# Query projection of a product-key expert layer: two of eight tiles from tokens not yet normed, row by row together

### Which function is being tuned?

```python
def rmsnorm(x, w):
    y = xf * lax.rsqrt(jnp.mean(xf * xf, axis=-1, keepdims=True) + EPS)
    return (y * w.astype(jnp.float32)).astype(x.dtype)
...
        h = h + m                                     # m: the mixers' output, mix @ w_out
        h = h + peer(rmsnorm(h, norm2_w[l]), peer_wq[l], peer_k1[l], peer_k2[l], peer_u[l], peer_v[l])
...
def peer(xn, w_q, sub_k1, sub_k2, u, v):
    q = (t @ w_q).astype(jnp.float32).reshape(n_tok, PEER_HEADS, 2, PEER_QDIM // 2)
    s1 = jnp.einsum('thd,kd->thk', q[:, :, 0], sub_k1.astype(jnp.float32))
    s2 = jnp.einsum('thd,kd->thk', q[:, :, 1], sub_k2.astype(jnp.float32))
    v1, i1 = lax.top_k(s1, PEER_TOPK)
    v2, i2 = lax.top_k(s2, PEER_TOPK)
```

### Which lines change?

Query tiles 28 and 29 (`N_RAW` to `N_SPLIT` - 1) are both multiplied out of the tokens not yet normed, feature row by feature row together; `part_done` counts a feature row once both tiles have used it. Tiles 30 to 35 stay products of high and low parts. The tiles that `split_q` copies inside ScalarE's norm, ahead of squares 4 and 6, are now 30 and 31 (before: 29 and 30); that behind the norm is 32, and it comes after the copies of `xh` (before: 31, ahead of them). The copy of tile 28's result stood after the fifth `xh`, and now those of tiles 28 and 29 stand after all eight.

```diff
+N_RAW = N_FEAT + KT
+N_SPLIT = N_RAW + 2
...
-            def project_raw(n):
-
+            for n in range(N_RAW, N_SPLIT):
                 pe.wait_ge(ring_loaded[n % 4], 16 * (n // 4 + 1))
                 wait_proj_evacuated(pe, n)
-                for k in range(KT):
-                    pe.wait_ge(raw_ready, KT + k + 1)
+            for k in range(KT):
+                pe.wait_ge(raw_ready, KT + k + 1)
+                for n in range(N_RAW, N_SPLIT):
                     for x in range(2):
                         mm = pe.matmul(bank[2 * (n % 2) + x][:, 0:PHALF], ring[:, n % 4, k * P:(k + 1) * P],
                                        xn[:, k, META + x * PHALF:META + (x + 1) * PHALF], start=(k == 0), stop=(k == KT - 1))
-                    mm.then_inc(part_done if k < KT - 1 else proj_done, 1)
-
-            project_raw(N_FEAT + KT)
+                    if k == KT - 1:
+                        mm.then_inc(proj_done, 1)
+                    elif n == N_SPLIT - 1:
+                        mm.then_inc(part_done, 1)
...
-            for n in range(N_FEAT + KT + 1, N_PROJ):
-                pe.wait_ge(qlo_ready, n - N_FEAT - KT)
+            for n in range(N_SPLIT, N_PROJ):
+                pe.wait_ge(qlo_ready, n - N_SPLIT + 1)
                 wait_proj_evacuated(pe, n)
-                split_product(2 * (n % 2), n % NU, n == N_FEAT + KT + 1).then_inc(proj_done, 1)
+                split_product(2 * (n % 2), n % NU, n == N_SPLIT).then_inc(proj_done, 1)
...
             def weighted(k):
                 if k == 4:
                     act.wait_ge(x_added, KT)
-                    split_q(N_FEAT + KT + 1)
+                    split_q(N_SPLIT)
                 if k == 6:
-                    split_q(N_FEAT + KT + 2)
+                    split_q(N_SPLIT + 1)
                 act.wait_ge(proj_dve, k + 1)
...
             norm(2, weighted, weight_row)
-            split_q(N_FEAT + KT + 3)
             for k in range(KT):
                 act.wait_ge(normed, norm_base[2] + k + 1)
                 act.activation(xh[:, k, :], xn[:, k, META:T], ACT.Copy).then_inc(xh_ready, 1)
-                if k == 4:
-                    from_pair(N_FEAT + KT, qh[:, 0, :], half=PHALF)
+            for n in range(N_RAW, N_SPLIT):
+                from_pair(n, qh[:, n - N_RAW, :], half=PHALF)
+            split_q(N_SPLIT + 2)
...
-            dve.wait_ge(proj_act, N_FEAT + 1)
-            dve.tensor_tensor(qh[:, 0, :], qh[:, 0, :], sq[:, 0, META:T], ALU.mult).then_inc(proj_dve, 1)
+            for hh in range(N_SPLIT - N_RAW):
+                dve.wait_ge(proj_act, N_FEAT + hh + 1)
+                dve.tensor_tensor(qh[:, hh, :], qh[:, hh, :], sq[:, 0, META:T], ALU.mult).then_inc(proj_dve, 1)
...
-            for n in range(N_FEAT + KT + 1, N_PROJ):
-                pool.wait_ge(qhi_ready, n - N_FEAT - KT)
-                if n == N_FEAT + KT + 3:
-                    pool.wait_ge(xl_ready, KT)
+            for n in range(N_SPLIT, N_PROJ):
+                pool.wait_ge(qhi_ready, n - N_SPLIT + 1)
                 pool.tensor_tensor(usp[:, n % NU, 1, :], ring[:, n % 4, :], usp[:, n % NU, 0, :].bitcast(F32), ALU.subtract
                                    ).then_inc(qlo_ready, 1)
```

More of the change, by code:

```diff
@@ L1080, in project_raw @@
                                        xn[:, k, META + x * PHALF:META + (x + 1) * PHALF], start=(k == 0), stop=(k == KT - 1))
-                    mm.then_inc(part_done if k < KT - 1 else proj_done, 1)
-            project_raw(N_FEAT + KT)
+                    if k == KT - 1:
+                        mm.then_inc(proj_done, 1)
+                    elif n == N_SPLIT - 1:
+                        mm.then_inc(part_done, 1)
             def first_scores(hh):
                 pe.wait_ge(proj_act, N_FEAT + hh + 1)
-                pe.wait_ge(proj_dve, KT + 1)
+                pe.wait_ge(proj_dve, KT + min(hh, 1) + 1)
                 if hh >= 2:
@@ L1093, in first_scores @@
                 mm.then_inc(head_scored, 1)
-            for n in range(N_FEAT + KT + 1, N_PROJ):
-                pe.wait_ge(qlo_ready, n - N_FEAT - KT)
+            for n in range(N_SPLIT, N_PROJ):
+                pe.wait_ge(qlo_ready, n - N_SPLIT + 1)
                 wait_proj_evacuated(pe, n)
-                split_product(2 * (n % 2), n % NU, n == N_FEAT + KT + 1).then_inc(proj_done, 1)
-                if n == N_FEAT + KT + 1:
+                split_product(2 * (n % 2), n % NU, n == N_SPLIT).then_inc(proj_done, 1)
+                if n == N_SPLIT:
                     pe.wait_ge(hsm_keys_loaded, 32)
-                if n >= N_FEAT + KT + 2:
-                    first_scores(n - N_FEAT - KT - 2)
+                first_scores(n - N_SPLIT)
             first_scores(PH - 2)
@@ L1455, in _ @@
                     split_q(n + 3)
-                if n >= N_FEAT + KT + 2:
-                    copy_head(n - N_FEAT - KT - 2)
+                copy_head(n - N_SPLIT)
             def gelu(n, j, round_=None):
@@ L1981, in _ @@
                 else:
-                    dve.wait_ge(proj_done, N_FEAT + KT + 1)
+                    dve.wait_ge(proj_done, N_SPLIT)
                 dve.tensor_tensor(xn[:, k, META:T], xn[:, k, META:T], sq[:, 0, META:T], ALU.mult).then_inc(normed, 1)
```

### What did one profiled run look like?

The page is one execution under the profiler, slowest core; times in us unless marked ns, Lnnn a source line. Parts: engine busy times, 40 slices in busy tenths (PEclk is TensorE's granted clock), DMA queues, the critical chain, the costliest instruction groups (busy, mean ns, idle before and its releaser), DMA issues.

```text
span 1930.1 us, 27624 instructions
## 1 busy us (share of the span) xinstructions
PE 1904.3 (99%) x10369; PEld 1711.3 (89%) x10369; DVE 1193.0 (62%) x2251; ACT 608.6 (32%) x926; POOL 1054.9 (55%) x683
## 2 busy tenths in 40 slices
PE   8999999999999999999999999999999999999997
PEld 4688778789999999999999999999999999999996
DVE  4656136678977877884343331134777777777776
ACT  3412133333333332423233332233333333333333
POOL 0000002223687868888888888846566666666311
PEclk9999998999999999999999999999999999999999
DMA  4495130333355545555555557788999999999971
GB/s 159 141 337 198 44 114 2 125 107 110 117 123 132 121 127 129 126 131 131 128 123 124 126 130 186 168 238 298 318 324 326 328 326 330 317 332 327 331 261 51
DMA packets 237279, 365.11 MB, mean 189 GB/s; under 512 B 87777, under 2 KB 178418, under 8 KB 236530
## 3 DMA queue, kind: packets, MB, share of 16 engines
q1 hardware_dynamic: 163570, 294.40, 45.9%
q0 software_dynamic: 72448, 67.41, 16.9%
q10 hardware_dynamic: 1152, 1.84, 0.3%
HBM read 290.17 MB, written 73.38 MB: 188 GB/s over the span
## 4 chain that ended last, share of the span: by engine, by line
PE 96%; DVE 3%; ACT 0%; issue 0%; DMA 0%; SPq 0%; DVEq 0%; ACTq 0%
PE bank L1123 32%; PE bank L1210 32%; PE bank L1132 10%; PE bank L618 8%; PE bank L1067 2%; PE bank L1038 1%; PE bank L993 1%; PE bank L636 1%; PE bank L1114 1%; PE bank L981 1%; PE bank L725 1%; PE bank L1167 1%; PE bank L629 0%; PE bank L970 0%; DVE xn L1588 0%; PE bank L950 0%
## 5 line engine op out<-in xcount | busy, mean ns | idle before, releaser
L2227 POOL DMA_INDIRECT gates_scratch<-gate_val,gate_at x384 | 643.9, 1677 | 138.1 <-issue 115.5
L1210 PE MATMUL bank<-W,vsp 128*128 128x448 f32 x3072 | 623.1, 366 | 0.0
L1210 PEld LDWEIGHTS bank<-W,vsp 128*128 128x128 f32 x3072 | 577.4, 188 | 45.1
L1123 PE MATMUL bank<-xh,usp 128*128 128x448 f32 x2048 | 594.0, 366 | 0.0
L1123 PEld LDWEIGHTS bank<-xh,usp 128*128 128x128 f32 x2048 | 385.2, 188 | 30.0 <-issue 0.2
L1123 PE MATMUL bank<-xl,usp 128*128 128x448 f32 x1024 | 374.4, 366 | 0.0
L2000 DVE TENSOR_TENSOR usp<-ring,usp 128x1024 fp32r<-128x1024 f32 x120 | 144.5, 1221 | 329.0 <-ACT usp L1441 328.7
L2110 DVE TENSOR_TENSOR vsp<-ring,vsp 128x1024 fp32r<-128x1024 f32 x128 | 156.9, 1226 | 180.0 <-ACT vsp L1528 180.0
L2246 POOL DMA_INDIRECT picked<-in_v,row_index x128 | 149.1, 1165 | 186.0 <-DVE acc L2129 162.9
L2253 POOL DMA_INDIRECT hid_b<-own_hidden_scratch,hid_index x128 | 189.2, 1479 | 59.0 <-issue 38.7
L1123 PEld LDWEIGHTS bank<-xl,usp 128*128 128x128 f32 x1024 | 192.7, 188 | 14.0
(11 more groups left out here) (336 smaller groups left out, 1718.7 us busy)
## 6 DMA issues: line engine op xcount, KB each, us to landing
ring<-in_u SPq DMA_DIRECT2D x128, 512.0 KB, 3.5
ring<-in_v SPq DMA_DIRECT2D x128, 512.0 KB, 5.5
hidden_scratch<-gl SPq DMA_DIRECT2D x128, 224.0 KB, 2.0
xn<-hidden_scratch SPq DMA_DIRECT2D x128, 224.0 KB, 5.9
G<-gates_scratch SPq DMA_DIRECT2D x120, 224.0 KB, 4.8
gates_scratch<-zero SPq DMA_DIRECT2D x32, 768.0 KB, 8.8
ring<-in_wproj SPq DMA_DIRECT2D x36, 512.0 KB, 3.9
own_hidden_scratch<-glo SPq DMA_DIRECT2D x64, 128.0 KB, 1.7
```

The lines of the kernel that those rows point to most:

```text
L1123: mm = pe.matmul(bank[b][:, 0:TA], w, src[:, k, 0:TA], start=(k == 0 and w is hi and src is xh), stop=(k == KT - 1 and w is lo))
L1210: mm = pe.matmul(bank[(k + 4) % 8][:, 0:TA], w, W[:, n % 4, z, :], start=(n == 0 and w is hi and z == 0), stop=(n == NE - 1 and w is lo))
L2227: pool.indirect_dma_start(gates_flat, bass.IndirectOffsetOnAxis(ap=gate_at[0:r, i, x:x + 1], axis=0), gate_val[0:r, i, hh, x - hh * TOPK:x ...
```

### How fast was the old version?

| | |
|---|---|
| time, median of 3 runs (lowest to highest) | 1932.61 us (1932.19 to 1932.68) |
| profiled execution: time / span of the trace | 1932.25 us / 1930.1 us |
| busy over the span: PE, PEld, DVE, ACT, POOL | 99%, 89%, 62%, 32%, 55% |
| chain that ended last: PE / DVE | 96% / 3% |
| granted TensorE clock, mean | 0.994 |

### What did the forecast say?

TensorE was taken to set the time from 412.8 us on. The root 13 us later and late copies put the split products at 428.4 instead of 414.5, 13.9 us later: 1946.5 us, range 1943 to 1950.

### Faster or slower?

Change in run time: +0.98%.

| | before | changed kernel |
|---|---|---|
| time, median (lowest to highest), 5 runs each | 1932.19 us (1932.07 to 1932.68) | 1951.26 us (1949.22 to 1953.55) |
| ratio, 95% interval | | 1.0098 (1.0087 to 1.0108) |
| profiled execution: time / span | 1932.25 / 1930.1 us | 1950.36 / 1948.5 us |

The change costs 19.1 us. The range forecast, 1943 to 1950 us, does not hold it: the direction was right, the size too small.

What follows compares the result with a forecast made beforehand.

Steps and rivals of the forecast that it cites:

- the holds: ScalarE's squares 4 and 6 wait for the copies of tiles 30 and 31, so the root comes 13 us later.
- TensorE's clock: TensorE's work behind the new waits: the prediction named no clock change, with project_ssd(7) from about 395 to 399.5.
- The exchange: Second raw tile for a split one: nearly even alone, first split product at about 415.7 instead of 414.5.
- the first hold: Square 4 waits until 388.7 for tile 30's copy; through VectorE's row 5, project_ssd(7) runs about 395 to 399.5.
- GpSimd's split beside VectorE: VectorE's step before project_ssd(7): up to 2 us more while GpSimd splits beside it.
- a plain step of 3.96 us: VectorE's step from square 6 to square 7, putting square 7 at about 408.8 after tile 31's copy at 404.6.
- the second hold: Square 6 waits for tile 31, loaded only after project_ssd(7): 4 us load and 1 copy give 404.6.
- The sum: Whole chain on TensorE: six split products start at about 428.4 instead of 414.5, 13.9 us later, and it stays.
- the wait behind the raw tiles: Raw tiles end at 426.4; last step's rows and tile 28's result copy hold split products until about 428.4.

### Why was the prediction right about the holds and missed TensorE's clock?

The change made the kernel 19.1 us slower (1932.19 to 1951.26 us). The main cause is not that two query tiles are multiplied from tokens not yet normed, but that ScalarE's copies of the high parts of tiles 30 and 31 moved ahead of its squares of feature rows 4 and 6, where their tiles are not yet loaded. ScalarE, which works through its list in order, holds those squares, and the root of the norm and all of TensorE's work behind it wait for them; part of the loss is that TensorE then runs at half clock. With only that order of copies put into the kernel before, and no second raw tile, it took 1947.67 us, 15.3 us over its 1932.34. With the two raw tiles kept and the copies put back, it took 1934.75 us, 2.4 over it.

**The exchange is nearly even, about 1.2 us: right, but for the clock.** The exchange is that of a split query tile for a second one in plain float32 out of tokens not yet normed (a raw tile), with its late copies. The forecast was that two raw tiles end at 413.5 us, and that the copy of tile 28's result, now behind all eight copies of the rows, holds the first split product until 415.7. With the copies in their old order the raw tiles ended at 413.33 and the product started at 415.55. The time was 2.4 us over the kernel before, as that product took 8.13 us, part of it at half clock, and the forecast gave it its old length. With the gap between them also filled with matmuls that nothing uses, it took 6.62, and the exchange cost 0.9 us (1932.96 against 1932.06).

**ScalarE holds the squares twice: right.** `project_ssd(k)` is TensorE's output projection of feature row k; when an odd one ends, its slot is free for the next query tile. The steps forecast were: square 4 waits for tile 30, VectorE's row 5 for square 4, `project_ssd(7)` for row 5, the load of tile 31 for `project_ssd(7)`, and square 6 for the copy of tile 31. All of them stand in the chain of waits of the changed kernel, with 3.11 and 3.75 us of loading on the path where before there was none. With only the first of the two early copies the kernel took 1940.06 us, 7.7 us over the kernel before, and the second copy adds 11.2: the first hold does not hide in the second.

**What the two holds cost: a little under-sized.** The forecast put 12.7 us on the holds. Three gaps open on TensorE in the changed kernel: ahead of the state product before `project_ssd(7)` (a product of the state-space mixer that stands between two projections), ahead of the root's sums, and between the raw tiles and the first split product. With matmuls that nothing uses in all three, the kernel is 15.2 us over the kernel before (1947.24 against 1932.06), and the exchange alone, filled in the same way, 0.9, so the holds cost 14.3 us at full clock, by medians. In the trace with the gaps filled, from the end of `project_ssd(5)` to the first raw matmul it is 27.6 us (383.08 to 410.67); the sum put forward was 26.9 (383.7 to 410.6). These 0.7 us are a balance. Square 4 began 4.4 us after `project_ssd(5)`, where 5.0 were put, and `project_ssd(7)` took 4.0 instead of 4.5. But from the start of square 4 to that of `project_ssd(7)` it was 7.6 us instead of 6.3, with 1.1 of it the state product ahead of `project_ssd(7)`, which the forecast did not name, and from square 6 to square 7 it was 4.75 instead of 4.2. The other 0.9 us lies within the spread of these runs, 1945.87 to 1948.17, of which the trace is the fastest.

The forecast allowed for GpSimd's split beside VectorE at the first hold, and put a plain step of 3.96 us at the second. VectorE's sum of squares takes 0.76 us alone and took 2.44 beside a split, at both holds; with only the order of the copies changed, where no split ran beside it at the second hold, it took 0.79 there. The Trainium skill, page "GPSIMD Engine Reference", section "Specifications", has GpSimd share its SBUF interfaces with VectorE, with contention for instructions of two SBUF inputs; the trace agrees, with 2.44 against 0.76 us for such an instruction.

**TensorE's clock: the step that failed.** The sum moved all of TensorE's work to a later time at the length that it had before. Its steps make TensorE wait ahead of `project_ssd(7)` and ahead of the root's sums, and it gave the work behind both waits its old price. In the changed kernel TensorE sat idle for 5.8 us ahead of the state product and for 7.1 us ahead of the root's sums, and the granted clock, 1.00 before the gaps, read 0.50 when it began again. `project_ssd(7)` took 5.57 us and the state product ahead of it 2.08. With TensorE kept busy in all its gaps by matmuls that nothing uses, the clock stayed at 1.00, the two took 4.00 and 1.13 us, and the time came down from 1951.26 to 1947.24: by medians, 3.9 us of the loss, measured each time over the kernel before, is half clock (19.1 less 15.2). In the two traces the way from the end of `project_ssd(5)` to the first raw matmul is 30.2 and 27.6 us, so 2.6 us of it show there; how the rest is spread over the runs no trace shows. The Trainium skill, page "TensorE: Matmul & The Clock Gate", section "What's actually happening", says that an idle TensorE is gated to 1.2 GHz and that activity releases it; the trace agrees, with 0.50 granted behind both gaps. The work behind gaps of this length had to be priced at half clock.

**The sum.** Forecast: 1.2 for the exchange and 12.7 for the holds, 13.9. Measured: 0.9, 14.3 and 3.9, together 19.1. The three are differences of the same medians, so they must add up; the clock is about three quarters of the 5.2 us that were missing. The forecast was also loosely added. From its 395 us, `project_ssd(7)` at 4.15 us (as in the trace before), 5 for load and copy and a step of 3.96 make 408.1, not 408.8, and the wait behind the raw tiles got 2.0 us, where its own working of the exchange has 2.2. As its terms stand they give about 13.4 us, so rounding brought it half a microsecond nearer, by luck.

**Why the range was too narrow.** The range was 1943 to 1950 us, and of the changed kernel's five runs only the fastest, 1949.22 us, lies in it. They spread over 4.3 us, where the five of the kernel before spread over 0.6, and its two sets of fifteen beside the experiments over 2.1 and 2.3. The two with a mean granted clock of 0.991 took 1949.22 and 1950.36 us, the three with 0.989 took 1951.26 to 1953.55. This fits a share of work at half clock that differs from run to run, and with all three gaps filled the runs spread over 2.3 us; a range around a kernel with new gaps has to hold that.

### What carries over to other kernels?

Each engine of this kernel runs its list in order: a copy that waits for a load holds everything listed behind it, here the squares that the next `project_ssd` needed, whose end in turn freed the slot for the next load. When an instruction is renumbered to another tile, look up which event frees that tile's slot and whether the instructions behind it feed that very event. And when a forecast opens gaps on TensorE as long as these, 5.8 and 7.1 us, price the work behind them at half clock.

### What did the runs show of the hardware beyond that?

Behind a gap of only 2.2 us on TensorE the clock fell in some traces and not in others: with the copies in their old order, and with the first two gaps filled, the first split product took 8.13 and 8.14 us, with the granted clock at or near 0.50 for some 3 us of it; in the changed kernel and in that with one hold, the same product behind the same gap took 6.62 and 6.63. Filling that gap with four matmuls took the kernel with the old order from 2.4 to 0.9 us over the kernel before. Without the filling, two of that kernel's ten runs took 1932.16 and 1933.04 us and the others 1934.53 to 1935.23, which fits a fall that comes in some runs only. What decides between the two cases, the runs do not show.
